# Layer norm statistics with tokens on partitions, spread back to rows by TensorE

**Profile.** The page is one execution under the profiler, slowest core; times in us unless marked ns, Lnnn a source line. Parts: engine busy times, 40 slices in busy tenths (PEclk is TensorE's granted clock), DMA queues, the critical chain, the costliest instruction groups (busy, mean ns, idle before and its releaser), DMA issues.

```text
span 2937.5 us, 53987 instructions
## 1 busy us (share of the span) xinstructions
PE 2658.4 (90%) x19652; PEld 2497.7 (85%) x19652; DVE 1121.2 (38%) x2614; ACT 1464.2 (50%) x2539; POOL 1871.3 (64%) x789
## 2 busy tenths in 40 slices
PE   4999889999989989998889978899898899878997
PEld 2887679999977789998889978799878899878997
DVE  3316634111145621225343364433433433463334
ACT  4326644434444543435555565555545555464555
POOL 6437646878855778773468756388535588535785
PEclk8999999999999999999999988999979999999999
DMA  6224434545534445542345533255423355323453
GB/s 242 89 79 158 144 107 140 182 164 180 185 129 136 165 158 183 181 157 76 101 149 184 180 115 123 88 185 179 135 80 115 109 185 180 128 73 115 151 180 127
DMA packets 115043, 421.45 MB, mean 143 GB/s; under 512 B 12768, under 2 KB 13792, under 8 KB 114400
## 3 DMA queue, kind: packets, MB, share of 16 engines
q1 hardware_dynamic: 114336, 413.39, 42.2%
q10 hardware_dynamic: 576, 6.23, 0.5%
HBM read 418.52 MB, written 1.05 MB: 143 GB/s over the span
## 4 chain that ended last, share of the span: by engine, by line
PE 45%; issue 31%; POOL 17%; DVE 4%; ACT 3%; POOLq 0%; DMA 0%; ACTq 0%; DVEq 0%; SPq 0%
POOL ring_low L2047 17%; PE bank L558 8%; PE bank L559 8%; PE bank L564 8%; PE bank L549 6%; PE bank L550 5%; PE bank L551 5%; PE bank L765 1%; PE bank L794 1%; PE bank L682 1%; ACT scr L1177 1%; ACT ring_high L1067 1%; DVE rstd L1529 1%; PE bank L679 0%; DVE scr L1508 0%
## 5 line engine op out<-in xcount | busy, mean ns | idle before, releaser
L2047 POOL TENSOR_TENSOR ring_low<-ring,ring_high 128x1024 fp32r<-128x1024 f32 x785 | 1871.1, 2406 | 1045.1 <-ACT ring_high L1067 706.9
L558 PE MATMUL bank<-high,ring_high 128*128 128x256 f32 (+1 forms) x3372 | 858.4, 290 | 20.4 <-ACT ring_high L1283 10.0
L559 PE MATMUL bank<-low,ring_high 128*128 128x256 f32 (+1 forms) x3372 | 850.8, 288 | 0.0
L558 PEld LDWEIGHTS bank<-high,ring_high 128*128 128x128 f32 x3372 | 648.3, 192 | 29.2 <-ACT ring_high L1283 11.4
L559 PEld LDWEIGHTS bank<-low,ring_high 128*128 128x128 f32 x3372 | 648.4, 192 | 6.4
L1283 ACT ACTIVATE ring_high<-ring 128x1024 fp32r<-128x1024 f32 x462 | 480.1, 1053 | 45.8 <-PE bank L558 32.8
L564 PE MATMUL bank<-high,ring_low 128*128 128x256 f32 (+1 forms) x3372 | 492.9, 288 | 2.3 <-POOL ring_low L2047 2.3
L564 PEld LDWEIGHTS bank<-high,ring_low 128*128 128x128 f32 x3372 | 445.7, 192 | 9.6 <-POOL ring_low L2047 3.9
L1067 ACT ACTIVATE ring_high<-ring 128x1024 fp32r<-128x1024 f32 x323 | 338.0, 1056 | 167.0 <-PE bank L558 52.9
L549 PE MATMUL bank<-hid_high,ring_high 128*128 128x256 f32 x1232 | 353.8, 287 | 22.8 <-POOL ring_low L2047 13.1
L551 PE MATMUL bank<-hid_high,ring_low 128*128 128x256 f32 x1232 | 352.6, 286 | 0.0
(11 more groups left out here) (201 smaller groups left out, 3451.6 us busy)
## 6 DMA issues: line engine op xcount, KB each, us to landing
ring<-in_units SPq DMA_DIRECT2D x785, 512.0 KB, 3.3
xt<-in_x ACTq DMA_DIRECT2D x1, 2048.0 KB, 14.0
nbias<-in_bias ACTq DMA_DIRECT2D x1, 1536.0 KB, 7.8
consts<-in_consts ACTq DMA_DIRECT2D x1, 1472.0 KB, 8.3
vt<-in_mem ACTq DMA_DIRECT2D x1, 1024.0 KB, 7.8
out_x<-xt SPq DMA_DIRECT2D x8, 128.0 KB, 1.7
cols<-in_cols SPq DMA_DIRECT2D x1, 711.0 KB, 8.1
```

The lines of the kernel that those rows point to most:

```text
L558: first = pe.matmul(out, w[0], x[0], start=start, stop=False)
L559: pe.matmul(out, w[0], x[1], start=False, stop=False)
L2047: pool.tensor_tensor(whole(ring_low, u), whole(ring, u), whole(ring_high, u).bitcast(fp32), ALU.subtract).then_inc(unit_ready, 1)
```

**Starting point.**

| what | value |
|---|---|
| time, median of 3 runs | 2934.83 us |
| time of the profiled execution, and its span | 2939.34 us, 2937.5 us |
| PE (matmul) busy | 2658.4 us (90%) |
| PEld (weight load) busy | 2497.7 us (85%) |
| DVE busy | 1121.2 us (38%) |
| ACT busy | 1464.2 us (50%) |
| POOL busy | 1871.3 us (64%) |
| mean granted TensorE clock | 0.96 |
| chain that ended last, by engine | PE 45%; issue 31%; POOL 17%; DVE 4%; ACT 3% |

**Reference program.**

```python
def layer_norm(x, g, b):
    xf = x.astype(jnp.float32)
    mu = jnp.mean(xf, axis=-1, keepdims=True)
    var = jnp.mean(jnp.square(xf - mu), axis=-1, keepdims=True)
    y = (xf - mu) * lax.rsqrt(var + LN_EPS) * g.astype(jnp.float32) + b.astype(jnp.float32)
    return y.astype(x.dtype)

def second_block(x, mem, ...):
    ...
    for i in range(DEPTH_2):
        ...  # y: self-attention or recurrent mixer
        x = layer_norm(ALPHA * x + y, ln_g[i, 0], ln_b[i, 0])
        x = layer_norm(ALPHA * x + memory_cross_attention(x, mem_k, mem_v, x_w_q[i], x_w_o[i]),
                       ln_g[i, 1], ln_b[i, 1])
        x = layer_norm(ALPHA * x + conv_glu_ffn(x, f_w_up[i], f_conv_w[i], f_conv_b[i], f_w_down[i]),
                       ln_g[i, 2], ln_b[i, 2])
    return x
```

**Change tried.** The sums of a layer norm now come out with tokens on partitions: the activations are the stationary operand, one column of the constant matrix the moving one, and mean and mean square of the two groups of 128 tokens stand in four columns. Variance, root and reciprocal are taken on two columns. TensorE then spreads a column over all partitions as a row, with the column broadcast as the stationary operand and the identity as the moving one, once for the mean and once for the scale. VectorE reads both rows from PSUM; the gain is multiplied in by VectorE, together with the scale; ScalarE adds the bias, first for the high part and then for the value, and the low part is formed from the scaled tile and the bias and no longer from the value.

```diff
+                def by_token(x, at, first=False, last=False):
+
+                    for i in range(2):
+                        mm = pe.matmul(banks[6][:, at + i:at + i + 1], x[:, P * i:P * (i + 1)], mean_of[:, 0:1],
+                                       start=first and i == 0, stop=last, skip_group_check=True)
+                    return mm
+
+                def spread(st):
+
+                    for name, b, at in (("mean", 7, 0), ("scale", 6, 6)):
+                        claim(b)
+                        pe.wait_ge(*when(st, name))
+                        for i in range(2):
+                            mm = pe.matmul(banks[b][:, P * i:P * (i + 1)], var[:, at + i:at + i + 1].broadcast_to([P, P]),
+                                           const("ident", P), start=(i == 0), stop=True, skip_group_check=True)
+                        mm.then_inc(*mark(stats_ready, st, name + "_row"))
+                        reader[b] = (st, name + "_read")
+
+                def stats_ffn(st, src):
+
+                    claim(6)
+                    for k in range(KD):
+                        pe.wait_ge(*when(st, "z", k))
+                        by_token(src(k), 0, first=(k == 0), last=(k == KD - 1))
+                        pe.wait_ge(*when(st, "sq", k))
+                        mm = by_token(sq(k), 2, last=(k == KD - 1))
+                    mm.then_inc(*mark(stats_ready, st, "stats"))
+                    reader[6] = (st, "statsread")
+                    spread(st)
+
+                def stats_tokens(st, src):
+
+                    last = KD - 1
+
+                    def after(m):
+                        if m < last:
+                            return
+                        pe.wait_ge(*when(st, "sqsum"))
+                        by_token(sums[:, 0:T], 0, first=True)
+                        by_token(sums[:, T:2 * T], 2)
+                        pe.wait_ge(*when(st, "z", last))
+                        by_token(src(last), 0, last=True)
+                        pe.wait_ge(*when(st, "sq", last))
+                        by_token(sq(last), 2, last=True).then_inc(*mark(stats_ready, st, "stats"))
+                        reader[5] = (st, "sqsum")
+                        reader[6] = (st, "statsread")
+                        spread(st)
+                    return after
...
-                        if mean:
-                            pe.wait_ge(*when(st, "zsum"))
-                            pe.matmul(banks[7][:, 0:T], weights, sums[:, 0:T], start=True, stop=False,
-                                      skip_group_check=True)
                         pe.wait_ge(*when(st, "sqsum"))
-                        pe.matmul(squares, weights, sums[:, 2 * T - n:2 * T], start=not mean, stop=False,
+                        pe.matmul(squares, ones[:, :], sums[:, 2 * T - n:2 * T], start=True, stop=False,
                                   skip_group_check=True)
-                        if mean:
-                            pe.wait_ge(*when(st, "z", last))
-                            pe.matmul(banks[7][:, 0:T], weights, src(last), start=False, stop=True,
-                                      skip_group_check=True)
                         pe.wait_ge(*when(st, "sq", last))
-                        pe.matmul(squares, weights, (sq if n == T else sq2)(last), start=False, stop=True,
+                        pe.matmul(squares, ones[:, :], (sq if n == T else sq2)(last), start=False, stop=True,
                                   skip_group_check=True).then_inc(*mark(stats_ready, st, "stats"))
-                        reader[5] = (st, "sqsum")
...
-                            after=stats_summed(f"ln{l}0", xin, True))
+                            after=stats_tokens(f"ln{l}0", xin))
                     project(f"x{l}q", UNITS[f"x{l}_q"], 8, split(0), T, ready=lambda k, l=l: (f"ln{l}0", "x", k))
                     mem_needs = [(f"x{l}q", "out", 7)] + ([("mem", "out", 7), ("mem", "vout", 7)] if l == 0 else [])
                     attention(f"x{l}t", mem_items(), mem_needs)
                     project(f"x{l}o", UNITS[f"x{l}_out"], 8, split(0), T,
                             ready=lambda k, l=l: (f"x{l}t", "o", k // 2),
-                            after=stats_summed(f"ln{l}1", xin, True))
+                            after=stats_tokens(f"ln{l}1", xin))
                     ffn(f"f{l}", split(0), lambda k, l=l: (f"ln{l}1", "x", k))
-                    stats(f"ln{l}2", xin, mean=True)
+                    stats_ffn(f"ln{l}2", xin)
...
+                def token_root(st):
+
+                    act.activation(rstd[:, 0:1], mean_of[:, 0:1], ACT.Sqrt)
+                    act.wait_ge(*when(st, "var"))
+                    act.activation(var[:, 4:6], var[:, 2:4], ACT.Sqrt, scale=-1.0).then_inc(*mark(act_done, st, "root"))
+
...
+                        bias = col("ln_b", KD * i + k)
                         act.wait_ge(*when(st, "t", k))
-                        act.activation(X(k, 0), tmp(k), ACT.Identity, scale=col("ln_g", KD * i + k),
-                                       bias=col("ln_b", KD * i + k)).then_inc(*mark(act_done, st, "value", k))
-                        act.activation(hi(k, 0), tmp(k), ACT.Identity, scale=col("ln_g", KD * i + k),
-                                       bias=col("ln_b", KD * i + k)).then_inc(*mark(act_done, st, "high", k))
+                        act.activation(hi(k, 0), tmp(k), ACT.Identity, bias=bias
+                                       ).then_inc(*mark(act_done, st, "high", k))
+                        act.activation(X(k, 0), tmp(k), ACT.Identity, bias=bias
+                                       ).then_inc(*mark(act_done, st, "value", k))
 
                 def attention(st, items, ada=None, late=None):
...
-                def centre(st, k):
-                    dve.tensor_tensor(tmp(k), X(k, 0), mu[:, :], ALU.subtract).then_inc(*mark(dve_done, st, "c", k))
-
-                def norm(st, dim, eps, mean=False):
+                def norm(st, dim, eps):
 
                     dve.wait_ge(*when(st, "stats"))
-                    b = banks[7]
-                    if mean:
-                        link(dve.tensor_copy(mu[:, :], b[:, 0:T]))
-                        link(dve.tensor_tensor(var[:, T:2 * T], mu[:, :], mu[:, :], ALU.mult))
-                        dve.tensor_tensor(var[:, 0:T], b[:, T:2 * T], var[:, T:2 * T], ALU.subtract
-                                          ).then_inc(*mark(dve_done, st, "statsread"))
-                        dve.wait_ge(*when(st, "statsread"))
-                        dve.tensor_scalar(var[:, 0:T], var[:, 0:T], 0.0, eps, ALU.max, ALU.add
-                                          ).then_inc(*mark(dve_done, st, "var"))
-                        for k in range(2):
-                            centre(st, k)
-                    else:
-                        dve.tensor_scalar(var[:, 0:T], b[:, T:2 * T], 1.0 / dim, eps, ALU.mult, ALU.add
-                                          ).then_inc(*mark(dve_done, st, "var"))
-                        ledger.at[(st, "statsread")] = ledger.at[(st, "var")]
+                    dve.tensor_scalar(var[:, 0:T], banks[7][:, T:2 * T], 1.0 / dim, eps, ALU.mult, ALU.add
+                                      ).then_inc(*mark(dve_done, st, "var"))
+                    ledger.at[(st, "statsread")] = ledger.at[(st, "var")]
                     dve.wait_ge(*when(st, "root"))
                     link(dve.reciprocal(rstd[:, 0:T], rstd[:, 0:T]))
+
+                def centre(st, k):
+                    dve.tensor_tensor(tmp(k), X(k, 0), banks[7][:, 0:T], ALU.subtract
+                                      ).then_inc(*mark(dve_done, st, "c", k))
+
+                def norm_tokens(st, i):
+
+                    b = banks[6]
+                    dve.wait_ge(*when(st, "stats"))
+                    dve.tensor_copy(var[:, 0:4], b[:, 0:4]).then_inc(*mark(dve_done, st, "mean"))
+                    ledger.at[(st, "statsread")] = ledger.at[(st, "mean")]
+                    dve.wait_ge(*when(st, "mean"))
+                    dve.tensor_scalar(var[:, 2:3], var[:, 0:1], var[:, 0:1], var[:, 2:3], ALU.mult, ALU.subtract)
+                    link(dve.tensor_scalar(var[:, 3:4], var[:, 1:2], var[:, 1:2], var[:, 3:4], ALU.mult, ALU.subtract))
+                    dve.tensor_scalar(var[:, 2:4], var[:, 2:4], 0.0, EPS_LN, ALU.min, ALU.subtract
+                                      ).then_inc(*mark(dve_done, st, "var"))
+                    dve.wait_ge(*when(st, "mean_row"))
+                    centre(st, 0)
+                    dve.wait_ge(*when(st, "root"))
+                    dve.reciprocal(var[:, 6:8], var[:, 4:6]).then_inc(*mark(dve_done, st, "scale"))
+                    centre(st, 1)
+                    dve.wait_ge(*when(st, "scale_row"))
+                    for k in range(KD + 2):
+                        if k < KD:
+                            dve.wait_ge(*when(st, "c", k))
```

(77 more changed lines are left out.)

**Estimate beforehand.** TensorE, 90% busy, was taken to stand still in layer norms on pure chain, so chain cuts come off the end. Eight attention norms give 22 us and four feed-forward norms 8, sum 30: 2905 us, range 2890 to 2922.

**Effect.** Change in run time: -0.16%.

The changed kernel takes 2931.43 us (median of 20 runs, 2927.79 to 2936.64) against 2935.11 us before: ratio 0.9984, 95% interval 0.9978 to 0.9991. It is faster by 3.7 us, 0.16%, where 30 us were forecast.

The account below looks back on a forecast made before the run.

Parts of the forecast that it names:

- 22 from eight attention norms: Attention norms: 2.7 us gained in each of eight by a shorter chain from finished sums to TensorE's resumption, 22 us.
- 8 from four feed-forward norms: Feed-forward norms: 2 us gained in each of four with the shorter chain, 8 us.
- what is cut from the chain comes off the end: Layer norms: TensorE's eleven waits, 81.9 us in all, are pure chain, so any cut there shortens the kernel.
- the price of the sums after feed-forward as eight one-column passes per tile: Feed-forward sums: eight narrow passes replace four full-width ones per tile; no gain at 0.12 us each, 3 us at half that.
- its strongest opposite case: Narrow passes at halved clock, 0.24 us each: feed-forward norms lose 8 us each, spreads 1 us per norm; near 2949 us; slower 0.05.
- TensorE's own work behind the gap as given: Behind each gap: the projection stays bound by TensorE; no cost for a changed clock was counted.
- a spread was put at 0.5 us: Layer norms: TensorE's spread is four narrow passes of 0.12 us, about 0.5 us; the mean's is partly hidden.
- The gap in an attention norm: From finished sums to TensorE resuming: about 4.4 us instead of 7.7.
- its terms, 2.7, 0.6 and 0.9: After the sums: first scaled tile 2.7 us later, its high part 0.6 us after that, the low part another 0.9 us.
- an operation that is held up: Norm chain: small SBUF operations may still be held up like the earlier 1.57 us step, by up to 1.1 us.
- VectorE's heavier work per tile: Projection behind a norm: VectorE's work per tile grows a little, yet TensorE remains the bound.

**Why the prediction was wrong.**

The forecast was 30 us less, 22 from eight attention norms and 8 from four feed-forward norms, and 3.7 us came. The chains behind the sums became shorter nearly as forecast. But the sums after the feed-forward parts became 14.1 us longer, because TensorE's clock fell to half under the one-column passes.

- The prediction said that in a layer norm TensorE only waits for a chain, so what is cut from the chain comes off the end. The first half held: from the finished sums to TensorE's first product the eight attention norms took 42.8 us in sum, 62.2 before, 2.4 us less each where 2.7 was counted. For the three feed-forward norms with a projection behind them it was 15.3 against 19.7 us, 1.5 each where 2 was counted.
- The step that failed most is the price of the sums after feed-forward as eight one-column passes per tile: "at 0.12 us that gains nothing, at half of it 3 us". They lost 14.1 us: behind the last residual operation the sums took 39.2 us in four norms instead of 25.1. In the last norm each of the first half of the passes took 0.11 us and each of the second half 0.21 us, since the granted clock fell from full to half while they ran back to back; in the four norms 29.9 of the 39.2 us were at half clock. The prediction named passes at half clock as its strongest opposite case, with 8 us a norm, and gave it too little weight: it was 3.5 us, because the clock fell on the way and not at the start.
- The main cause of the measured outcome is therefore TensorE's clock under one-column passes. With only the moving operand widened to 128 equal columns, passes and loads unchanged, the kernel took 2898.4 us, 33 us less than the changed kernel. The clock stayed full through the sums after feed-forward, which took 26.2 us in four norms, near the 25.1 of the kernel before. With the feed-forward norms put back alone it took 2911.5 us. About 10 us of either gain is no part of this cause: it is the attention of the third layer, which neither edit touches and which came out at full clock in both.
- The second step that failed: it took TensorE's own work behind the gap as given. In the attention norms TensorE resumed sooner and then ran longer at half clock, 37.0 us in sum against 30.5, which costs half of the difference, 3.3 us. When products whose result nobody reads filled TensorE's waits in each norm, on top of the widened sums, it resumed at full clock at all eleven places, and the attention norms with what follows them were 16.1 us shorter. The old kernel pays most of this price too; it was never in the sum.
- The balance: -19.4 and -4.4 from the two chains, -1.0 behind the last sums, +14.1 for the sums, +3.3 and -0.5 for the projections at half clock behind attention and feed-forward norms, +2.9 for the last products of the feed-forward parts, which ran more at half clock (12.2 us of them, 6.8 before): -5.0 us, and the stretches between norms read -5.2. It is a reading of one trace each. With the third layer's attention held at full clock in both kernels by eight products ahead of it, the change was worth 10.2 us (2930.6 to 2920.4). So the change is faster, but whether by 4 or by 10 us is chance: it depends on where the clock falls. Neither is near 30.
- Sizes that were off: a spread was put at 0.5 us, and its four passes last 1.1 to 1.2 us at half clock and 0.68 us at full clock with the widened sums. The gap in an attention norm was put at 4.4 us (its terms, 2.7, 0.6 and 0.9, add up to 4.2) and came out at 5.3. With 1.1 us allowed for an operation that is held up, 2.7 us were counted; one such operation did take 1.10 us.
- VectorE's heavier work per tile didn't matter, as predicted: TensorE waited for low parts eleven times in the changed kernel, once for each projection behind a norm and at most 1.9 us.

The Trainium skill, page "TensorE: Matmul & The Clock Gate", section "Part 1: The HAM clock gate", says that "the default state is throttled, and activity releases the throttle". The trace agrees for the gaps: in the kernel before, the granted clock was 0.50 when TensorE resumed after 7.7 us without work. It also shows TensorE busy and throttled at once: over 6.80 us of one-column passes without a gap the granted clock was 0.50.

**What to carry to other kernels.**

Narrow fp32 passes with full 128x128 loads saved no time on TensorE here: at full clock 1 and 128 columns cost the same 0.11 us, and the clock fell under the narrow ones. So pad them, and after any change that takes work from TensorE look at the granted clock of the stretch and of the one behind it. Where a chain with TensorE idle is cut, price the stage behind it at the clock that it will have. And where two ablations don't add up, cut the traces at milestones first: a stretch that neither touches may have switched between the two clock levels.

**What the runs showed of the hardware.**

- A stretch of 23.9 us at half clock, costing 10 us, stood behind 0.98 us of idle time ahead of an attention. TensorE was busy all through it (23.90 us of 23.90). It was in the traces of the kernel before, of the changed one and of the one with TensorE's waits in the norms filled. It was absent in three others that differ from them only in their norms, and in both kernels in which eight products filled that wait. So filling the wait was enough, and the wait alone doesn't bring the fall: the three others had it too, 0.98 us with the feed-forward norms put back and with the widened sums, 1.15 us with the attention norms put back. Why they escaped stays open.
- A VectorE operation on two columns took 1.10 us in the first norm of the changed kernel and 0.17 us in the last, where GpSimd had no more work. In the first norm it ended at 1397.93, and GpSimd's running subtraction (1395.57, 2.33 us) at 1397.90. The Trainium skill, page "SBUF — State Buffer", section "SBUF: two separate sides", describes the port pair that VectorE and GpSimd share as "an exclusive lock, not a bandwidth split". The trace fits that, and no run here took GpSimd's work away to show it. On the chain it cost little: from the copy to the scale's spread it was 2.37 us in the first norm (1398.51 - 1396.14) and 2.18 us in the last (2917.74 - 2915.56).
